# A hybrid attention and SwiGLU layer: mask product, weight casts, gate/up order and the last two down chunks rearranged

**Profiler page.** The page is one execution under the profiler, slowest core; times in us unless marked ns, Lnnn a source line. Parts: engine busy times, 40 slices in busy tenths (PEclk is TensorE's granted clock), DMA queues, the critical chain, the costliest instruction groups (busy, mean ns, idle before and its releaser), DMA issues.

```text
span 1689.1 us, 26641 instructions; the slowest of 8 cores (1677.2 to 1689.1 us)
## 1 busy us (share of the span) xinstructions
PE 1621.3 (96%) x10774; PEld 1000.8 (59%) x10774; DVE 500.1 (30%) x837; ACT 270.2 (16%) x466; POOL 98.9 (6%) x144
## 2 busy tenths in 40 slices
PE   5989998999999999989999999999999999999995
PEld 2778886455555555444444444444444488888884
DVE  0063110155655656981000000110000011111168
ACT  0210100144444342332000000000000000000000
POOL 3100000000000000000010010000000000100000
PEclk9999999999999999999999999999999999999997
DMA  9999889667844384545448476444444264455533
GB/s 139 167 165 171 138 98 119 112 104 121 137 88 74 99 274 112 167 139 120 75 75 143 75 113 106 75 75 75 76 76 80 44 200 70 69 81 87 88 109 138
DMA packets 154447, 188.96 MB, mean 112 GB/s; under 512 B 54959, under 2 KB 101807, under 8 KB 152792
## 3 DMA queue, kind: packets, MB, share of 16 engines
q0 software_dynamic: 64448, 122.69, 45.2%
q1 hardware_dynamic: 86796, 59.85, 13.3%
q10 hardware_dynamic: 3084, 4.72, 2.2%
HBM read 278.42 MB, written 36.21 MB: 186 GB/s over the span
## 4 chain that ended last, share of the span: by engine, by line
PE 82%; DVE 8%; DMA 6%; issue 3%; POOL 1%; ACT 1%; DVEq 0%; POOLq 0%; ACTq 0%; SPq 0%
PE psf L338 60%; PE psf L422 13%; DMA vd<-vst 3%; DMA xTo<-xTo 2%; PE psf L436 2%; DVE Y L1100 1%; DMA wdB<-wd 1%; DVE Y L1096 1%; DVE xr L1038 1%; DVE xr L1054 1%; PE psf L347 1%; PE psf L480 1%; PE psf L481 1%; PE psf L561 1%; DVE xr L1058 1%
## 5 line engine op out<-in xcount | busy, mean ns | idle before, releaser
L338 PE MATMUL psf<-x1T,gu 128*128 128x512 bf16 x2816 | 610.4, 380 | 1.0 <-ACT x1T L784 1.0
L338 PEld LDWEIGHTS psf<-x1T,gu 128*128 128x128 bf16 x2816 | 275.8, 98 | 334.4 <-issue 4.1
L1081 DVE TENSOR_TENSOR hTa<-psf,sgt 128x512 bf16<-128x512 f32 x64 | 44.3, 692 | 392.5 <-PE psf L338 389.6
L803 ACT ACTIVATE sgt<-psf 128x512 f32<-128x512 f32 x88 | 52.7, 598 | 540.3 <-PE psf L338 540.3
L422 PE MATMUL psf<-xTh,ring 128*128 128x512 bf16 x512 | 126.9, 379 | 0.0
L422 PE MATMUL psf<-xTo,ring 128*128 128x512 bf16 x512 | 124.9, 379 | 0.9 <-DVE vst L829 0.9
L338 PE MATMUL psf<-ring,xTh 128*128 128x256 bf16 x1024 | 114.2, 274 | 3.8 <-DVE vst L829 3.6
L338 PE MATMUL psf<-wdB,hTa 128*128 128x256 bf16 x1024 | 117.0, 273 | 0.7 <-DMA wdB<-wd 0.7
L338 PE MATMUL psf<-wdA,hTa 128*128 128x256 bf16 x1024 | 117.0, 273 | 0.0
L338 PEld LDWEIGHTS psf<-ring,xTh 128*128 128x128 bf16 x1024 | 100.7, 98 | 16.8 <-issue 4.3
L338 PEld LDWEIGHTS psf<-wdB,hTa 128*128 128x128 bf16 x1024 | 100.1, 98 | 12.5 <-issue 0.9
(11 more groups left out here) (157 smaller groups left out, 1398.3 us busy)
## 6 DMA issues: line engine op xcount, KB each, us to landing
gu<-wgu POOLq DMA_DIRECT2D x44, 1024.0 KB, 8.4
wdA<-wd POOLq DMA_DIRECT2D x16, 704.0 KB, 14.0
wdB<-wd POOLq DMA_DIRECT2D x16, 704.0 KB, 14.1
xTh<-xTh POOLq DMA_DIRECT2D x8, 1024.0 KB, 41.0
ring<-winqk POOLq DMA_DIRECT2D x8, 1024.0 KB, 11.7
wob<-wout POOLq DMA_DIRECT2D x4, 2048.0 KB, 27.6
woc<-wob POOLq DMA_DIRECT2D x8, 1024.0 KB, 13.6
vd<-vst SPq DMA_DIRECT2D x96, 64.0 KB, 20.7
```

Source lines behind the costliest of these rows:

```text
L338: ins = e.matmul(ps[:, 0:width], lhsT=lhs(k), rhs=rhs(k), start=(k == 0), stop=(k == n - 1))
L803: e.activation(out=sgt[tb][:, :], in_=bank(name)[:, :], func=AF.Silu).then_inc(free[PS[name][0]], 1)
L1081: e.tensor_tensor(out=hT_ap(f, slice(tb * 512, (tb + 1) * 512)), in0=bank(name)[:, :], in1=sgt[tb][:, :], op=ALU.mult).then_inc(free[PS[na ...
```

**Starting point.**

- time, median of 3 runs: 1692.45 us (1691.13 to 1696.37)
- profiled execution: its own time: 1690.73 us
- its span on the slowest core (3); all cores: 1689.1 us; 1677.2 to 1689.1 us
- TensorE (PE) busy: 1621.3 us, 96%
- VectorE (DVE), ScalarE (ACT), GpSimd (POOL) busy: 30%, 16%, 6%
- chain that ended last: PE 82%, DVE 8%, DMA 6%
- `wob<-wout` cast, issue to landing: 27.6 us (2048 KB, x4)
- `ring<-winqk` load of a head's weights: 11.7 us (1024 KB, x8)
- `gu<-wgu` load of a gate and up tile: 8.4 us (1024 KB, x44)

**Computes.**

```python
hcat = x @ w_in                                   # (B,S,4608)
q_d, k_d, v_d, u_sg, v_sg, q_m = split(hcat)
o_dil = dilated_mixture_attn(q_d, k_d, v_d, rel_bias)   # 8 heads, 3 patterns
v = layer_norm(gelu(v_sg), sg_ln_g, sg_ln_b)            # 4 groups of 128
w = where(tril, w_spatial, 0)                           # causal mask
o_sg = gelu(u_sg) * (w @ v_chunk + b_spatial)           # chunks of 128 tokens
o_mem = memory_cross_attn(q_m, mem, w_mem_kv)           # 4 heads
mix = concat([o_dil, o_sg, o_mem]) @ w_out
x = layer_norm(alpha * x + mix, ln1_g, ln1_b)
f = (silu(x @ w_gate) * (x @ w_up)) @ w_down            # D_FF = 5632
x = layer_norm(alpha * x + f, ln2_g, ln2_b)
```

**Change tried.** The product of the spatial weights with the mask moves from ahead of the third V projection to ahead of the second, behind the copies of the bias table. The cast of each output weight chunk is issued one head later, ahead of the next projection weights. The first three gate and up tiles run on the first half of the rows before the second; their silu results have two buffers of their own, and the last tile's layer norm and its transposes move behind tiles. In the last two down chunks the row tiles alternate, chunk 7 one tile behind chunk 6; chunk 7's weights are first cast into DRAM, and loaded from there in four pieces. The second layer norm of a tile follows its own statistics.

```diff
-GU_ORDER = [(0, 0), (1, 0), (0, 1), (1, 1)] + [(f, tb) for f in range(2, NF) for tb in range(2)]
+GU_ORDER = [(f, tb) for tb in range(2) for f in range(3)] + [(f, tb) for f in range(3, NF) for tb in range(2)]
-DN_ORDER = ([(c, t) for c in range(6) for t in range(8)] + [(6, t) for t in range(4)] + [(7, t) for t in range(4)]
-            + [(c, t) for t in range(4, 8) for c in (6, 7)])
+DN_ORDER = ([(c, t) for c in range(6) for t in range(8)] + [(6, 0)]
+            + [ct for t in range(1, 8) for ct in ((6, t), (7, t - 1))] + [(7, 7)])
...
+    sge = [A("sge0", [128, 512], F32, 32 * K), A("sge1", [128, 512], F32, 34 * K)]
...
+    def sg_of(n):
+        return (sge if n < 6 else sgt)[n % 2]
...
# TensorE
-                    if n < 2:
-                        transposes(6 + n)
+                    if n == 1:
+                        transposes(6)
                     group(("up", f, tb), lambda k: w[:, k, 128:256], lambda k: x1T[:, k, tb * 512:(tb + 1) * 512])
+                    if n == 2:
+                        transposes(7)
...
+                    for k in range(NF):
+                        if (c, t) == (7, 0) and k % 11 == 0:
+                            e.wait_ge(wd7_in[k // 11], 16)
...
# ScalarE
-                ln1_copies(7)
-                e.wait_ge(x1_piece, 24)
...
-                    if n < 2:
-                        transposed(6 + n)
+                    if n == 1:
+                        transposed(6)
+                    if n == 2:
+                        ln1_copies(7)
+                        transposed(7)
...
# VectorE
-                    if p == 2:
                         e.wait_ge(c2_in, 48)
                         e.tensor_tensor(out=wsTm[:, :, :], in0=wsTf[:, :, :],
...
-                steps = ln1_norm(7, steps)
-
-                for f, tb in GU_ORDER:
+                for n, (f, tb) in enumerate(GU_ORDER):
+                    if n == 1:
+                        steps = ln1_norm(7, steps)
...
+                        if i == 0:
+                            e.wait_ge(ln2_std, t + 1)
+                            e.reciprocal(out=mv[:, 2:3], in_=mv[:, 2:3]).then_inc(dve_step, 1)
...
-                        if t >= 1:
-                            steps = ln2_norm(t - 1, steps)
-                steps = ln2_norm(7, steps)
+                        steps = ln2_norm(t, steps)
...
# GpSimd
-                    if h < 4:
-                        cast(d_wob.ap()[h], d_wout.ap()[h]).then_inc(wob_out, 16)
                     wait_full(e, qk_names(h)[-1])
+                    if 1 <= h < 5:
+                        cast(d_wob.ap()[h - 1], d_wout.ap()[h - 1]).then_inc(wob_out, 16)
                     cast(ring[h % 2][:, :, :], piece(d_winqk, h + 2)).then_inc(ring_in[h % 2], 16)
...
                     wait_full(e, ("dn", c - 2, 7))
-                    load_wd(c)
+                    if c < 7:
+                        load_wd(c)
+                    if c == 4:
+                        cast(d_wdb.ap(), d_wd.ap()[7]).then_inc(wdb_out, 16)
+
+                e.wait_ge(wdb_out, 16)
+                for i in range(4):
+                    e.dma_start(out=wdb[1][:, 11 * i:11 * i + 11, :],
+                                in_=d_wdb.ap().rearrange("p (k c) -> p k c", c=256)[:, 11 * i:11 * i + 11, :]).then_inc(wd7_in[i], 16)
```

More of the change, by code:

```diff
@@ L130, in build_program @@
     d_x1 = nc.dram_tensor("x1d", [1024, 2048], F32)
+    d_wdb = nc.dram_tensor("wdb", [128, NF * 256], BF16)
     d_wob = nc.dram_tensor("wob", [4, 128, 16 * 512], BF16)
@@ L222, in Yc, with y_pieces @@
         return Y0[:, :, :] if c == 0 else Y1[:, c - 1, :, :] if c < 5 else Y5[:, :, :]
+    def y_pieces(t):
+        return ((Y1[:, :, t, :], 256, 4), (Y5[:, t:t + 1, :], 1280, 1), (Y0[:, t:t + 1, :], 0, 1),
+                (Yr[t % 4][:, :].rearrange("p (c d) -> p c d", d=256), 1536, 2))
     def Yt(c, t):
@@ L272, in build_program @@
         x1_out = [sem(f"x1_out{t}") for t in range(8)]
+        wdb_out, wd7_in = sem("wdb_out"), [sem(f"wd7_in{i}") for i in range(4)]
         gu_in, wd_in = [sem(f"gu_in{i}") for i in range(3)], [sem("wd_in0"), sem("wd_in1")]
@@ L615, in _ @@
                     group(("gate", f, tb), lambda k: w[:, k, 0:128], lambda k: x1T[:, k, tb * 512:(tb + 1) * 512])
-                    if n < 2:
-                        transposes(6 + n)
+                    if n == 1:
+                        transposes(6)
                     group(("up", f, tb), lambda k: w[:, k, 128:256], lambda k: x1T[:, k, tb * 512:(tb + 1) * 512])
+                    if n == 2:
+                        transposes(7)
                 for c, t in DN_ORDER:
-                    if t == 0:
+                    if t == 0 and c < 7:
                         e.wait_ge(wd_in[c % 2], 64 * (c // 2 + 1))
@@ L625, in _ @@
                         wait_free(e, ("up", NF - 1, t // 4))
-                    group(("dn", c, t), lambda k: hT_ap(k, slice(t * 128, (t + 1) * 128)), lambda k: wdb[c % 2][:, k, :], 256, NF)
+                    ps = begin(("dn", c, t))
+                    for k in range(NF):
+                        if (c, t) == (7, 0) and k % 11 == 0:
+                            e.wait_ge(wd7_in[k // 11], 16)
+                        ins = e.matmul(ps[:, 0:256], lhsT=hT_ap(k, slice(t * 128, (t + 1) * 128)), rhs=wdb[c % 2][:, k, :],
+                                       start=(k == 0), stop=(k == NF - 1))
+                    ins.then_inc(full[PS["dn", c, t][0]], 1)
             @block.scalar
@@ L800, in _ @@
                     wait_full(e, name)
-                    if f >= 1:
-                        wait_free(e, ("up", f - 1, tb))
-                    e.activation(out=sgt[tb][:, :], in_=bank(name)[:, :], func=AF.Silu).then_inc(free[PS[name][0]], 1)
-                    if n < 2:
-                        transposed(6 + n)
+                    if n >= 2:
+                        wait_free(e, ("up",) + GU_ORDER[n - 2])
+                    if n == 6:
+                        e.wait_ge(x1_piece, 24)
+                    e.activation(out=sg_of(n)[:, :], in_=bank(name)[:, :], func=AF.Silu).then_inc(free[PS[name][0]], 1)
+                    if n == 1:
[3 more added lines that the diff above has]
+                        transposed(7)
                 for t in range(8):
@@ L1080, in _ @@
                     wait_free(e, ("gate", f, tb))
-                    e.tensor_tensor(out=hT_ap(f, slice(tb * 512, (tb + 1) * 512)), in0=bank(name)[:, :], in1=sgt[tb][:, :],
+                    e.tensor_tensor(out=hT_ap(f, slice(tb * 512, (tb + 1) * 512)), in0=bank(name)[:, :], in1=sg_of(n)[:, :],
                                     op=ALU.mult).then_inc(free[PS[name][0]], 1)
@@ L1085, in ln2_norm @@
                     mv = mv_d[:, t, :]
[L1086 to L1089, removed]
                     if t == 0:
                         e.wait_ge(ln2_in, 32)
-                    for ap, lo, n in ((Y1[:, :, t, :], 256, 4), (Y5[:, t:t + 1, :], 1280, 1), (Y0[:, t:t + 1, :], 0, 1),
-                                      (Yr[t % 4][:, :].rearrange("p (c d) -> p c d", d=256), 1536, 2)):
+                    for i, (ap, lo, n) in enumerate(y_pieces(t)):
                         g_ap = ln2g[:, lo:lo + 256 * n].rearrange("p (c d) -> p c d", d=256)
@@ L1097, in ln2_norm @@
                                                op1=ALU.mult).then_inc(dve_step, 1)
+                        if i == 0:
+                            e.wait_ge(ln2_std, t + 1)
+                            e.reciprocal(out=mv[:, 2:3], in_=mv[:, 2:3]).then_inc(dve_step, 1)
+                            steps += 1
                         steps += 1
```

**Effect.** Change in run time: -0.82%.

The changed kernel takes 1679.93 us, the median of four executions (1677.58 to 1801.03 us); the ratio to the time before is 0.9918 (95% interval 0.9895 to 0.9941). By the ratio, on 1692.45 us, that is 13.9 us less, where 21 were forecast; the medians lie 12.5 us apart. The profiled execution has spans of 1663.2 to 1678.7 us on the eight cores.

The account below looks back on a forecast made before the run. The prediction took TensorE, busy for 96% of the span, to bound the kernel. Its terms, 7 + 5 + 4 + 7 - 1 = 22 us, of which it kept 21, gave 1671 us, range 1664 to 1681.

Parts of the forecast that it names:

- The mask product, counted at 7 us: Spatial-weight mask product, done a projection earlier: TensorE's one 7.0 us wait for it goes, counted as 7 us gained.
- its inputs are there and the wait goes: Step for the spatial-weight mask product: a projection earlier its inputs are ready, so TensorE's 7.0 us wait disappears.
- The casts of the output weights, counted at 5 us: Stretch where TensorE is busy 41.4 of 48 us, waiting for copies of V: 5 us counted from moving the casts.
- The gate and up order, counted at 4 us: Three tiles ahead of the second half cover the 5.0 us wait for normalised rows; late transposes cost about 1: 4 net.
- The tail, counted at 7 less 1: Behind TensorE's last product, about 7 of 21 us go as VectorE keeps up; chunk 7's weights lose 1 at most.
- The loss of up to 1 us at the last chunk's weights: Chunk 7's weights are wanted after two products, not four; in bf16 about 8.5 us, four pieces: at most 1 us lost.
- The way to a slower time: Attention head weights, queued behind a 27.6 us cast, come some 10 us late in four heads: about 1708 us; slower 0.03.

**Why the prediction was right in direction and the gain a third smaller.**

**Main cause.** The time fell by 13.9 us because of two pieces alone: the order of the gate and up tiles, and the tail behind the down product. With the mask product and the weight casts both put back to their old places the kernel took 1679.2 us (0.9923 of before, interval 0.9899 to 0.9947), with them 1679.93 us (0.9918). The mask product and the casts, counted at 12 us in the sum, were worth nothing that could be measured. Of the gain, 5.4 us lie between the output projection and the last gate and up product (710.3 us before, 704.9 after, means over the eight cores) and 7.9 us behind it (328.7 and 320.8); these two pieces had been counted at 10 us together. They were not put back one by one; which gave how much is read from where the time went. So the measured time lies in the forecast range, 1664 to 1681 us, although more than half of the sum, 12 of 22 us, did not come: that is luck, and the width of the range.

**The mask product, counted at 7 us, was worth 0.** The prediction took a wait of 7.0 us for it as gained, since a projection earlier its inputs are there. The wait did go. But TensorE came 7.6 us earlier on core 3 (at 168.9 us, before at 176.5) to the keys of the memory tokens, and their weights (`kvs`) are loaded behind a run of other loads that keeps the DMA engines full. GpSimd issues them behind the last products that read the masked weights, and so 8 us earlier too, from 141.8 us on instead of 150.0. Yet they took longer to land. The loads on core 3, before and then after (line, issuer, durations of the issues in ns, first and last issue; the first two of the four are for the keys, and the longest landing is that of the second of them):

```profile
L1132 POOL DMA_DIRECT2D kvs<-wkv x4: 740/754/770, 150.0 to 184.9; - x4
...
DMA to landing us min/median/max: 12.4/19.5/26.5
```

```profile
L1150 POOL DMA_DIRECT2D kvs<-wkv x4: 740/754/770, 141.8 to 188.2; - x4
...
DMA to landing us min/median/max: 11.1/25.1/40.5
```

And the products that need them, before and then after (start, duration, count, idle time before):

```profile
176.51 7.15 PE L338 MATMUL psf<-memTb,kvs 128*128 128x256 bf16 x64
```

```profile
175.87 5.12 PE L350 MATMUL psf<-memTb,kvs 128*128 128x256 bf16 x32 [6.96 <-DMA kvs<-wkv]
183.25 3.65 PE L350 MATMUL psf<-memTb,kvs 128*128 128x256 bf16 x32 [2.27 <-DMA kvs<-wkv]
```

The second load, issued some 0.8 us behind the first, landed at about 183 us, and at 177 before, where it was wanted at 180: it had 3 us of slack against the 7.6 that TensorE gained. TensorE waited 9.2 us there, and its next 32 products took 5.12 us instead of 3.65, at a granted clock of 0.58. On the mean of the eight cores it was through with these products at 184.7 us, and at 183.6 in the kernel before: the 7 us were gone by then. The queues of core 3 from 141 to 182.3 us after the change (packets, MB, share of 16 engines):

```profile
q0 software_dynamic: 2761, 5.48, 90.5%
q1 hardware_dynamic: 3129, 1.43, 17.2%
```

The casts that GpSimd issues and the writes of V that the sync engine issues fill the engines together. The Trainium skill says of this, in "DMA: Bandwidth & Descriptors", section "Issuing engines are not separate DMA queues", that transfers run on the same 16 DMA engines and interleave whichever engine started them; the two rows, 90.5% and 17.2%, together the whole of the engines, agree.

The cause was shown by taking 2 of the 8 loads of earlier rows out. Then no core waited for those weights. On the mean of the eight cores, in one trace of each kernel, TensorE was through with the keys at 174.7 us with the mask product at its new place and at 184.0 with it put back (172.5 to 176.2 and 182.2 to 185.8 on the single cores), and the first attention score came at 323.7 and at 330.9 us: 7.2 us for the mask's place. With all loads the first score came at 333.6 us with the new place and at 330.6 with the old, and with the casts put back, at 330.9 with the new and at 332.0 with the old: no gain that stands out from the 2.0 us by which the same program moved there between two executions. The step that failed is "its inputs are there and the wait goes", taken as 7 us at the end: the next wait behind it had too little slack, and the trace of before had already shown the DMA engines full, with a share of 1.07 on core 3 from 85 to 177 us.

**The casts of the output weights, counted at 5 us, were worth 0.** The prediction took 5 us from the waits of the slowest core: TensorE was busy for 41.4 of 48 us there, waiting for copies of V. In the kernel before that was 7 us on core 3, but core 0 was busy for all of the same stretch:

```profile
263.00:311.00 48.00, 48.00 (x328) 31.81 (x326) 3.96 (x10) 6.62 (x15) 0.00 (x0) 1.00 0.93 121
```

All waits for copies of V together were 7.2, 3.8 and 5.9 us on the three slowest cores, at most 2.2 on the other five, and 2.5 us on the mean. So 5 us was a number of some cores in one execution. After the change these waits are at most 1.5 us on any core, as the prediction meant, and core 3 is busy for all of 45 us there:

```profile
265.00:310.00 45.00, 45.00 (x336) 32.75 (x335) 3.54 (x9) 5.97 (x13) 0.74 (x1) 1.00 0.74 138
```

The stretch is clean, but the core had lost as much ahead of it: besides the wait for the keys' weights it was busy for 45.86 of the 50 us from 215 to 265, and for 49.94 before, with one wait of 4.1 us for which the profile names no releaser. It came to the first attention score at 341.0 us, and at 340.1 before. With the casts alone put back the kernel took 1675.86 us, no slower. The step that failed is the size: the slowest core's own waits were taken for waits of the kernel, and TensorE was to come there 7 us earlier, which it did not. With the casts put back the waits for copies of V were at most 3.5 us on any core, though the order was the old one; why so little is open.

**The gate and up order, counted at 4 us, brought 5.4.** The prediction had the 5.0 us wait for the last normalised rows covered by three tiles of work, less 1 us for transposes that come late. Here the mechanism held. TensorE on core 3, before and then after (start, duration, count, idle time before):

```profile
750.07 1.86 PE L572 MATMUL psf<-identb,xb 128*128 128x128 bf16 x16 [5.01 <-ACT xb L778]
751.72 9.05 PE L338 MATMUL psf<-x1T,gu 128*128 128x512 bf16 x32
```

```profile
753.32 10.52 PE L350 MATMUL psf<-x1T,gu 128*128 128x512 bf16 x48
764.81 1.05 PE L584 MATMUL psf<-identb,xb 128*128 128x128 bf16 x16 [0.97 <-ACT xb L798]
767.69 12.68 PE L350 MATMUL psf<-x1T,gu 128*128 128x512 bf16 x58 [1.82 <-ACT x1T L804]
```

What was left out of the sum is that the wait also cost time behind it: 32 products took 9.05 us, where 48 take 10.52, that is 7.0 for 32, so 2.0 us more. Behind that wait of 5.0 us the granted clock was at half, 1.2 GHz, and then at full again (window, busy time by engine with instructions, TensorE clock, DMA share, GB/s):

```profile
751.80:755.20 3.40, 3.40 (x11) 1.16 (x9) 2.66 (x6) 2.54 (x4) 0.00 (x0) 0.50 0.21 70
756.00:760.00 4.00, 4.00 (x21) 1.80 (x19) 2.59 (x3) 2.04 (x3) 0.00 (x0) 1.00 0.11 40
```

After the change two waits of 0.97 and 1.82 us remain, more than the 1 us counted, and behind the second the granted clock is 1.00 (767.8 to 771.2 us). So 5.0 + 2.0 + 0.8 (an earlier wait for the transposed rows) - 2.8 is 5.0 us, near the 5.4 of the stage.

**The tail, counted at 7 less 1, brought 7.9.** VectorE kept up at one tile in two products, as forecast: the part behind TensorE, from its last product to the end of the slowest core, fell from 20.8 to 13.5 us. The loss of up to 1 us at the last chunk's weights did not come. As a cast they had landed after up to 16.9 us and TensorE had waited 0.7; already in bf16, the four pieces landed after

```profile
DMA to landing us min/median/max: 4.6/7.0/9.4
```

and TensorE no longer waited. So 7.3 + 0.7 is 8.0 us, near the 7.9 of the stage. The order of the row tiles, the bf16 copy and the order of the second layer norm were not put back one by one; what each gave is read from the traces alone.

**The way to a slower time did not come about.** The prediction gave 1708 us if the weights of four heads came 10 us late each (40 us on its 1671 would be 1711). The loads of a head's weights, now behind the casts, did land later, in 28.1 us against 11.7 (median), but a head lasts about 39 us and no core's TensorE waits for them:

```profile
ring<-winqk POOLq DMA_DIRECT2D x8, 1024.0 KB, 28.1
```

The waits in the heads that are new on some cores, up to 7.0 us for V tiles, came also with mask product and casts both put back (6.3 us on one core), where the program up to the output projection is that of the kernel before; there they were at most 1.1 us. So they differ between executions of one program and are not shown to come from the change.

**What to carry to other kernels.**

A wait of the busiest engine is worth its length only if the next thing it meets has as much slack: ahead of a stretch in which the DMA engines are full, look up when the next loads land, and count the wait as moved until they land earlier too. Read a wait on all cores before counting it, since a number of the slowest core can be a matter of one execution. A wait inside a busy stretch can cost more than itself, through the slower clock behind it (2.0 us on top of 5.0 here), and a last stage that normalises tile by tile should get its tiles at the pace at which it works them off.

**What the runs showed that was not expected.**

- The loads of the memory tokens' weights (`kvs`), issued 8 us earlier, landed 6 us later (183 against 177 us on core 3). GpSimd's queue moved 5.48 MB from 141 to 182.3 us, against 4.34 MB from 141 to 177 in the kernel before; the next weight load, issued at 169.5 us and so ahead of the landing, is in the larger number. That it delayed them was not tried by itself, and why they landed later stays open.
- An issue of a transfer can itself take long: on core 4, after the change, the sync engine needed 23.15 us to issue one load of V tiles, which landed 30.3 us after its issue began. It isn't new with the change: in the kernel before the longest such issue on core 3 took 20.70 us. The row of the chain that ended last:

```profile
378.03 23.15 SPq L1290
```

- Putting two groups of products for the memory tokens behind one more pass over the earlier rows, with the same work and the same transfers, cost some 30 us over the changed kernel (1709.61 against 1679.93 us). GpSimd issues its loads in program order, and two later ones stood behind the moved groups: TensorE waited 14.8 and 20.2 us for them on core 0.
